# Second convolution gate and queries as seven block products per pair; modulation sum behind the first head's state products

### What does this kernel compute?

```python
mod = (jax.nn.silu(cond) @ w_mod + b_mod)[:, None, :]
sh1, sc1, g1, sh2, sc2, g2 = jnp.split(mod, 6, axis=-1)
h = rmsnorm(x, norm1_w) * (1 + sc1) + sh1
(u_in, gate_b, gate_c, q, k, v, g_out, lr_f, lr_b,
 gate_br_conv, gate_br_gla) = jnp.split(h @ w_in, points, axis=-1)
y_conv = gate_b * conv3_rows(gate_c * u_in, conv_w, conv_b, rows, row_len)
y_gla, s_f, s_b = gla_mixer(q, k, v, g_out, lr_f, lr_b, ...)   # q is scaled by 128 ** -0.5
merged = (jax.nn.sigmoid(gate_br_conv) * (y_conv @ w_br_conv)
          + jax.nn.sigmoid(gate_br_gla) * (y_gla @ w_br_gla))
x = x + g1 * (merged @ w_out)
...  # then a mixture of 64 experts, 8 per token, and a shared one
```

### What does the change do?

`gb` and `q` join the pairs that are done in seven block products. Their weight sums lie in buffers that are free that early. The sums of features move ahead of the low-rank decays. VectorE's factors (`tail_f`, `key_f`, `qry_f`, `cum` times `k` or `q`) and the modulation additions are ordered anew, and one modulation unit moves behind the second unit of `q` in the load list. The first head's scores come before the last two products of `go`, and the modulation sum comes behind the first head's state products (`up`) and half of its gate product. The deferred products `p3` and `p4` of the second pair of `gb` follow the first tile of `k`; those of `q` follow the first half of the first tile of `v`.

```diff
-    places = [("k", 0), ("k", 1), ("q", 0), ("q", 1), ("v", 1), ("go", 1), ("go", 1), ("go", 1),
+    places = [("k", 0), ("k", 1), ("q", 1), ("q", 1), ("v", 1), ("go", 1), ("go", 1), ("go", 1),
...
-PAIRS = [("go", 0), ("go", 1), ("gbc", 2), ("gbc", 3)] + [("gbg", i) for i in range(4)]
+PAIRS = [(name, i) for name in ("gb", "q", "go") for i in range(2)] + [("gbc", 2), ("gbc", 3)]
+PAIRS += [("gbg", i) for i in range(4)]
+GB, Q, GO, GATES = 0, 2, 4, 6
...
+def projection_jobs():
+    jobs = [("gc", c) for c in range(CT)] + block_products(GB) + block_products(GB + 1)
+    jobs += [("k", 0), ("p3", GB + 1), ("p4", GB + 1)] + [("k", c) for c in range(1, CT)]
+    jobs += block_products(Q) + block_products(Q + 1)
+    return jobs + [("v", 0), ("p3", Q + 1), ("p4", Q + 1), ("v", 1), ("v", 2)]
...
 def output_gate_jobs():
     jobs = []
     for d in range(2):
-        jobs += block_products(d) + [("kt", d, h) for h in range(NH)]
-    return jobs + [("p3", 1), ("p4", 1)]
+        jobs += block_products(GO + d) + [("kt", d, h) for h in range(NH)]
+    return jobs + [("sc", d, 0) for d in range(2)] + [("p3", GO + 1), ("p4", GO + 1)]
...
-    jobs += [("sc", d, 0) for d in range(2)]
-    jobs += [("mod", 1)]
     for h in range(NH):
         jobs += [("up", d, h) for d in range(2)]
-        jobs += [("gbc", h), ("o", h)]
+        jobs += [("gbc", h)] + [("mod", 1)] * (h == 0) + [("o", h)]
...
@@ VectorE, ahead of the scan of the decays
+            sum_weights(GB)
+            conv_input(0)
+            sum_weights(GB + 1)
+            conv_input(1)
...
@@ VectorE, behind the convolution
-            for d in range(2):
-                for n, f in enumerate((tail_f, key_f, qry_f, cum)):
-                    if d == 0 and n % 2 == 0:
-                        for k in (n, n + 1):
-                            add_modulation(dve, 1, k, link)
-                    dve.wait_ge(S["exp_ready"], 4 * d + n + 2)
-                    src, job = (kT, ("k", NH - 1)) if n < 2 else (qT, ("q", NH - 1))
-                    drained(dve, job)
-                    dve.tensor_tensor(f[:, d], f[:, d], src, ALU.mult).then_inc(S["fac_ready"], 1)
...
+            sum_weights(Q)
+            add_modulation(dve, 1, 0, link)
+            factor(0, 0)
+            factor(0, 1)
+            add_block("p2", "p1", Q, 0, 0)
+            sum_weights(Q + 1)
+            add_block("p5", "p7", Q, 1, 1)
+            add_modulation(dve, 1, 1, link)
+            add_block("p3", "p6", Q, 0, 1)
+            add_block("p2", "p1", Q + 1, 0, 0)
+            add_block("p5", "p7", Q + 1, 1, 1)
+            add_modulation(dve, 1, 2, link)
+            add_block("p3", "p6", Q + 1, 0, 1)
+            for d, n in ((0, 2), (0, 3), (1, 0), (1, 1), (1, 2), (1, 3)):
+                factor(d, n)
+            dve.wait_ge(S["fac_ready"], 8)
+            sum_weights(GO)
+            add_modulation(dve, 1, 3, link)
             add_modulation(dve, 1, 4, link)
-            sum_weights(1)
+            sum_weights(GO + 1)
...
```

More of the change, by code:

```diff
@@ L119, in plan_units @@
     return units
-PAIRS = [("go", 0), ("go", 1), ("gbc", 2), ("gbc", 3)] + [("gbg", i) for i in range(4)]
-GO_PAIRS = 2
+PAIRS = [(name, i) for name in ("gb", "q", "go") for i in range(2)] + [("gbc", 2), ("gbc", 3)]
+PAIRS += [("gbg", i) for i in range(4)]
+GB, Q, GO, GATES = 0, 2, 4, 6
 def pair_of(name, n):
@@ L130, in block_products @@
 def block_products(g):
-    last = [] if g in (0, GO_PAIRS) else [g - 1]
-    return ([("p1", g)] + [("oT", h) for h in range(NH) if g == GO_PAIRS + 1] + [("p5", g)] + [("p3", n) for n in last]
+    last = [] if g in (GB, Q, GO, GATES) else [g - 1]
+    return ([("p1", g)] + [("oT", h) for h in range(NH) if g == GATES + 1] + [("p5", g)] + [("p3", n) for n in last]
             + [("p6", g)] + [("p4", n) for n in last] + [("p2", g), ("p7", g)])
@@ L161, in plan_jobs @@
     jobs += [("z", d, h) for d in range(2) for h in range(NH)]
-    for name in ("gc", "gb", "k", "q"):
-        jobs += [(name, c) for c in range(CT)]
-    jobs += [("v", t) for t in range(NT)]
+    jobs += projection_jobs()
     jobs += output_gate_jobs()
-    jobs += [("sc", d, 0) for d in range(2)]
-    jobs += [("mod", 1)]
     for h in range(NH):
         jobs += [("up", d, h) for d in range(2)]
-        jobs += [("gbc", h), ("o", h)]
+        jobs += [("gbc", h)] + [("mod", 1)] * (h == 0) + [("o", h)]
         if h + 1 < NH:
             jobs += [("sc", d, h + 1) for d in range(2)]
-    for g in range(GO_PAIRS, len(PAIRS)):
+    for g in range(GATES, len(PAIRS)):
         jobs += block_products(g)
@@ L202, in program @@
     for g in range(len(PAIRS)):
[L203 to L207, removed]
+        first, second, third = {GB: (1, 2, 3), Q: (5, 0, 1)}.get(g, (4 + 2 * (g % 2), 5 + 2 * (g % 2), 1 if g == Q + 1 else 3))
+        block_bank.update({(name, g): first for name in ("p1", "p6", "p7", "p4")})
+        block_bank.update({(name, g): second for name in ("p5", "p3")})
+        block_bank["p2", g] = third
     apart = [("mod", 1), ("mod", 2)] + list(block_bank)
@@ L419, in program, with weight_sums @@
         feature_sums = at(a_sums, 4, 4, HALF)
-        weight_sums = [at(a_mix + 1536 * i, 3, 4, P) for i in range(2)]
+        def weight_sums(g, n):
+            early = (a_rms, a_gla)[g % 2]
+            return at(early if g < GO else a_mix + 1536 * (g % 2), 3, 4, P)[:, n]
         sem_names = ("mods_stored mods_spread sum_chain no_rows_ready rows_zeroed token_no_ready places_ready first_tile_summed spilled shared_done shared_folded cond_in strips_ready shared_in chosen_ready perm_ready order_ready vals_ready tokens_ready moe_done norm_w_in routed_ready final_sq final_sqrt final_ready mean_ready low_summed ssil_ready state_done out_done zeroed scale_ready norm2_in small_in x_in state_in wd_in lr_in mod_b_in router_in x_again_in "
@@ L510, in feature_block @@
             return hT[:, 4 * i:4 * i + 4, HALF * j:HALF * j + HALF]
-        gate_rows_of = {"go": y_gla, "gbc": g_conv, "gbg": g_gla}
+        block_scale = {"q": float(P) ** -0.5}
+        gate_rows_of = {"gb": gb_sb, "q": qT, "go": y_gla, "gbc": g_conv, "gbg": g_gla}
         def gate_block(g, i, j):
@@ L1231, in vector_part_a, with block_sum, sum_weights, add_block @@
             free(modulated(6, bank(("xT", 6))), ("xT", 6))
+            def block_sum(out, a, b, op=ALU.subtract):
+                link(dve.tensor_tensor(out, a, b, op))
+                dve.sem_inc(S["block_sums"], 1)
+            def sum_weights(g):
+                unit_arrived(dve, PAIRS[g])
+                if g >= 2:
+                    full(dve, ("p3", g - 2))
+                s1, s2, s4 = (weight_sums(g, n) for n in range(3))
+                block_sum(s1, weight_block(g, 1, 0), weight_block(g, 1, 1), ALU.add)
+                block_sum(s2, s1, weight_block(g, 0, 0))
+                block_sum(weight_block(g, 1, 0), weight_block(g, 0, 0), weight_block(g, 1, 0))
+                block_sum(s4, weight_block(g, 0, 1), s2)
+            def add_block(product, copied, g, i, j):
+                drained(dve, (copied, g))
+                full(dve, (product, g))
+                block = gate_block(g, i, j)
+                src = bank((product, g))[:, 0:HALF]
+                if PAIRS[g][0] in block_scale:
+                    ins = dve.scalar_tensor_tensor(out=block, in0=src, scalar=block_scale[PAIRS[g][0]], in1=block,
+                                                   op0=ALU.mult, op1=ALU.add)
+                else:
+                    ins = dve.tensor_tensor(block, block, src, ALU.add)
+                free(ins, (product, g))
+            def rows_complete(name, n):
+                for product in ("p2", "p3", "p4", "p5"):
+                    drained(dve, (product, pair_of(name, n)))
+            dve.wait_ge(S["features_ready"], 3)
+            for k in (0, 1, 2, 3, 6, 7):
+                drained(dve, ("xT", k))
+            t1, t2, t3, t4 = (feature_sums[:, n] for n in range(4))
+            block_sum(t1, feature_block(0, 1), feature_block(0, 0))
+            block_sum(t2, feature_block(1, 1), t1)
+            block_sum(t3, feature_block(1, 1), feature_block(0, 1))
+            block_sum(t4, feature_block(1, 0), t2)
             for name, dst in (("lrp", lr_part), ("lr", lrT)):
@@ L1242, in vector_part_a, with conv_input @@
             drained(dve, ("z", 1, NH - 1))
+            def conv_input(n):
+                job = ("gc", n)
+                full(dve, job)
+                drained(dve, ("u", n))
+                line = gated_u[:, n, :]
+                dve.tensor_tensor(line[:, 1:CTX + 1], bank(job)[:, 0:CTX], u_sb[:, n, 0:CTX], ALU.mult)
+                lat = line[:, CTX + 2:].rearrange("p (r t) -> p r t", t=GRID + 2)[:, :, 1:GRID + 1]
+                ins = dve.tensor_tensor(lat, bank(job)[:, CTX:TOK].rearrange("p (r t) -> p r t", t=GRID),
+                                        u_sb[:, n, CTX:TOK].rearrange("p (r t) -> p r t", t=GRID), ALU.mult)
+                free(ins, job)
```

(178 more changed lines are left out.)

### Where does the old version spend its time?

How to read it: one execution, slowest core, us unless ns; L and a number is a source line. 1 busy time by engine, 2 the same in 40 slices (tenths; PEclk the granted TensorE clock), 3 DMA queues, 4 the chain that set the end, 5 groups by cost and what they waited for, 6 DMA issues and landing times.

```text
span 937.0 us, 13929 instructions
## 1 busy us (share of the span) xinstructions
PE 897.1 (96%) x5263; PEld 516.7 (55%) x5263; DVE 453.4 (48%) x821; ACT 194.1 (21%) x337; POOL 90.1 (10%) x194
## 2 busy tenths in 40 slices
PE   5899999999999999999999999999998999899996
PEld 2455569879995687444444453545453545354532
DVE  4229969846788346444334433242333233323267
ACT  3150611313210013122121111121112121111111
POOL 3000000000000000312121111111111111111100
PEclk9999999999999999999999999999999999999999
DMA  9999354644568847899999999999999999999996
GB/s 345 356 400 358 118 199 135 210 148 135 195 218 307 325 192 275 327 412 420 420 419 420 420 420 421 420 421 420 420 420 422 420 421 420 421 421 422 415 417 244
DMA packets 84463, 321.35 MB, mean 343 GB/s; under 512 B 9690, under 2 KB 38542, under 8 KB 55465
## 3 DMA queue, kind: packets, MB, share of 16 engines
q1 hardware_dynamic: 70368, 289.43, 77.7%
q0 software_dynamic: 8640, 21.47, 5.9%
q10 hardware_dynamic: 5384, 9.51, 2.8%
HBM read 296.79 MB, written 33.59 MB: 353 GB/s over the span
## 4 chain that ended last, share of the span: by engine, by line
PE 86%; DMA 6%; DVE 3%; issue 2%; SPq 1%; ACT 1%; DVEq 0%; POOLq 0%; ACTq 0%
PE bank L685 25%; PE bank L714 13%; PE bank L2094 13%; PE bank L2199 7%; PE bank L671 5%; PE bank L2321 4%; PE bank L2306 4%; DMA arena<-expert_rows 3%; DMA arena<-in_w_mod_dram 2%; PE bank L2186 2%; PE bank L2349 2%; PE bank L665 2%; PE bank L638 2%; DVE arena L526 1%; PE bank L703 1%
## 5 line engine op out<-in xcount | busy, mean ns | idle before, releaser
L685 PE MATMUL bank<-arena 128*32 128x512 f32 (+2 forms) x1568 | 251.2, 598 | 6.7 <-issue 6.7
L685 PEld LDWEIGHTS bank<-arena 128*32 128x32 f32 (+2 forms) x1568 | 88.4, 122 | 164.2 <-issue 164.2
L714 PE MATMUL bank<-arena 128*32 128x512 f32 (+2 forms) x784 | 127.8, 595 | 4.4 <-issue 4.0
L2094 PE MATMUL bank<-arena 128*128 128x384 f32 x384 | 126.5, 487 | 2.4 <-ACT arena L1842 2.4
L2094 PEld LDWEIGHTS bank<-arena 128*128 128x128 f32 x384 | 71.9, 190 | 51.8 <-issue 4.4
L714 PEld LDWEIGHTS bank<-arena 128*32 128x32 f32 (+2 forms) x784 | 42.1, 121 | 67.1 <-issue 65.2
L719 DVE SCALAR_TENSOR_TENSOR arena<-bank,arena 128x512 f32<-128x512 f32 x35 | 26.3, 751 | 102.8 <-PE bank L714 102.6
L2199 PE MATMUL bank<-arena 128*128 128x192 f32 x448 | 74.0, 326 | 0.0
L2199 PEld LDWEIGHTS bank<-arena 128*128 128x128 f32 x448 | 72.8, 190 | 0.5 <-issue 0.2
L727 ACT ACTIVATE arena<-arena 128x1024 f32<-128x1024 f32 x35 | 40.2, 1148 | 157.8 <-DVE arena L723 154.1
L526 DVE SCALAR_TENSOR_TENSOR arena<-arena 128x2048 f32<-128x2048 f32 x28 | 64.6, 2348 | 3.2 <-DMA arena<-in_w_mod_dram 2.8
(11 more groups left out here) (270 smaller groups left out, 865.3 us busy)
## 6 DMA issues: line engine op xcount, KB each, us to landing
arena<-in_w_up_e_dram SPq DMA_DIRECT2D x64, 1024.0 KB, 29.2
arena<-in_w_down_e_dram SPq DMA_DIRECT2D x64, 1024.0 KB, 29.0
arena<-in_w_gate_e_dram SPq DMA_DIRECT2D x64, 1024.0 KB, 26.8
arena<-in_w_mod_dram SPq DMA_DIRECT2D x24, 1024.0 KB, 7.3
arena<-in_w_in_dram SPq DMA_DIRECT2D x22, 1024.0 KB, 8.0
expert_rows<-arena SPq DMA_DIRECT2D x6, 2048.0 KB, 22.2
arena<-expert_rows SPq DMA_DIRECT2D x12, 1024.0 KB, 23.2
arena<-in_w_out_dram SPq DMA_DIRECT2D x4, 1024.0 KB, 9.8
```

Source lines behind the costliest of these rows:

```text
L685: ins = pe.matmul(bank[off:off + width, :], x_T[:, k, off:off + width], w[:, :, k, :], start=(k == 0), stop=(k == KT - 1))
L714: ins = pe.matmul(banks[5 + i][off:off + width, :], actT_e[:, P * k + off:P * k + off + width], w[:, k, 512 * i:512 * i + 512], start=(k = ...
L2094: ins = pe.matmul(ps[:, 0:TOK], w[:, k, P * (n % 2):P * (n % 2) + P], hT[:, k, :], start=(k == 0), stop=(k == KT - 1))
```

### How fast was the old version?

| what | before |
|---|---|
| median of three runs | 939.05 us |
| profiled execution, its time / its span | 938.73 us / 937.0 us |
| TensorE busy, instructions | 897.1 us (96%), 5263 |
| VectorE busy, instructions | 453.4 us (48%), 821 |
| ScalarE busy, instructions | 194.1 us (21%), 337 |
| chain that ended last, by engine | PE 86%, DMA 6%, DVE 3%, issue 2% |
| mean granted TensorE clock | 0.994 |

### What was expected?

TensorE was taken to bound the stretch from first gate to output gates. Savings of 4.7 and 1.53 us, together 6.2, less about 3 us of waiting and 0.7 us of handovers, left 2.5 us: 936.5 us, range 932.8 to 939.6.

### What happened to the run time?

New time over old: 1.0036, so close to no change.

The changed kernel takes 942.68 us (median of 21 runs, 939.39 to 947.36) beside 939.2 us for the kernel before (21 runs, 938.0 to 940.59). The ratio is 1.0036, with a 95% interval from 1.0026 to 1.0046: slower by 3.5 us, outside the range given. Its runs also spread over 8 us, where those of before spread over 2.6 us.

The account below looks back on a forecast made before the run.

Parts of the forecast that it names:

- Seven block products save 1.18 us a pair: TensorE's projections: a pair of tiles takes 9.17 us instead of 10.35 us by columns; four pairs save 4.7 us.
- The wait of 1.53 us ahead of the modulation sum goes: TensorE ahead of the modulation sum: 3.7 us of other products then stand before it, so the 1.53 us wait goes.
- The first unit of the values waits for a slot of the ring: Values' load: slot free near 130 us, start near 135 us; TensorE, there at 131.6 us, waits about 3 us.
- Bank handovers: Result banks passed between the engines: may cost 0.7 us beyond the wait for the values.
- A wait costs its own length: TensorE's waits: counted at their own length, about 3 us and 0.7 us, with no slower work behind them.
- The strongest way to a slower time: Last output-gate unit: its late load and VectorE's queue stop TensorE another 5 us, about 941.5 us; chance of slower 0.13.
- The expert stage starts and ends earlier or later with TensorE: Expert stage: released by TensorE's own progress, it should start and end earlier by the 2.5 us gained.

### Why was the prediction wrong?

The prediction was 936.5 us, a gain of 2.5 us; the change cost 3.5 us. The main cause of the outcome is two waits of TensorE that VectorE's new order made, 3.39 us ahead of the values, for a load, and 3.16 us at the last transposes of the key tails (keys times a factor, transposed between the products of the output gate), for a result bank, and a lower clock at both, which made the work behind them 5.0 us longer in the profiled run. With the fourth modulation unit loaded behind the values instead of ahead of them, and the addition that empties that bank moved ahead of four weight sums, and nothing else changed, both went and the kernel took 935.47 us, 7.2 us less than the changed kernel and 3.5 us less than the kernel before.

Summed for the profiled run, a gain of 2.5 us had been forecast and a loss of 5.8 us came: 8.3 us apart, of which 5.0 us are the slower work, 2.9 us waits for result banks (3.6 us against the 0.7 us allowed) and 0.4 us the wait for the values. Without the slower work the waits of 7.0 us would cost 0.8 us more than the 6.2 us saved, by this sum, an estimate; the six quickest of the changed kernel's 21 runs, 939.39 to 940.31 us, lie about there.

- *Seven block products save 1.18 us a pair, 4.7 us in all.* This held on TensorE: the first pair of queries took 9.26 us, where 9.17 had been costed from the pairs already there. No run has the block products alone.
- *The wait of 1.53 us ahead of the modulation sum goes.* It held: with that move alone in the kernel before the time fell by 1.7 us.
- *The first unit of the values waits for a slot of the ring of load buffers that VectorE's second modulation frees, and TensorE stands about 3 us.* It held: the slot was free at 130.1 us (forecast near 130), the load landed at 135.7 (135) and the wait was 3.39 us. That it came so close is in part luck, as TensorE also arrived 0.8 us later than forecast, at 132.4 instead of 131.6. Loading the fourth modulation unit behind the values, with VectorE's work unchanged, removed this wait and 4.9 us.
- *Bank handovers, the waits of one engine until another has emptied or filled a result bank, cost 0.7 us more.* This is the step that failed: they cost 3.6 us. One handover among the queries took 0.47 us. The one that mattered was not looked for: the transposes of the fourth head's key tails use the bank that holds a product of the first output-gate pair, and the addition that empties it stood in VectorE's queue behind six factors (products with the keys or queries, 10.1 us), two modulations (9.4 us) and eight weight sums (6.4 us). It came at 171.29 us, where in the kernel before it had come at 165.68 us, and TensorE waited 3.16 us. Moving that one addition, 0.35 us long, ahead of four of the sums removed the wait and took the time to 940.02 us. The Trainium skill, "TensorE: Matmul & The Clock Gate", section "Architectural detail: the array is 16× 32×32, not 1× 128×128", calls VectorE's queue a strict FIFO; the trace agrees, as the addition waited its turn though its product had been there since about 166 us.
- *A wait costs its own length.* The sum assumed this silently, and it failed too. In the changed kernel's profile the granted clock fell to 0.50, the level of 1.2 GHz, at both waits, and the same products took 1.8 and 3.2 us longer. The Trainium skill, "TensorE: Matmul & The Clock Gate", section "HAM oscillation — how this bites in real kernels", describes products that start at the lower clock behind a wait for a DMA; here they did so behind the wait for VectorE, while behind the values' wait, which was for a DMA, they started at 1.00 and the clock was at 0.50 only 1.2 us later.
- *The strongest way to a slower time* was named as a late load of the last output-gate unit behind all the factors, 941.5 us. Its time came within 1.2 us and VectorE's queue was part of it, but by luck in part: of the 6.4 us lost at that place in the profiled run, 3.2 us were the lower clock, and the load was not the cause: it held VectorE up by 0.61 us, and with the list reordered so that it landed in time the key-tail wait was still 2.77 us.
- *The expert stage starts and ends earlier or later with TensorE.* It held within 2 us: the heads ran 6.0 us late, the first large products of the experts 7.2 us (403.37 against 396.19), and the span ended 5.3 us late.

With the two waits gone, 3.5 of the forecast saving of 6.2 us are left. Waits of 1.8 us for VectorE's additions explain most of the difference. In that kernel's profile another 1.1 us was lost ahead of the change's new waits: TensorE reached the queries at 117.06 us, against 115.95 in the changed kernel's profile, as 16 records near 26 us took 7.09 instead of 5.40 us at the lower clock. Together these give that profile's span, 3.3 us shorter than before. Open is how far this carries over to the other runs, and what the clock alone costs.

### What carries over to other kernels?

Work that is saved on the bounding engine and paid on another must be followed through the other's queue in order, down to each small operation that frees a result bank or a buffer slot, not only to the large ones. In a ring of buffers filled in list order, look at which engine frees the slot of each load; an item that is used late should not hold a slot whose next item is needed early. Price a wait of TensorE of some 3 us above its own length, since slower products can follow it (here 1.8 and 3.2 us).

### What was not expected of the hardware?

The lower clock follows waits of nearly the same length in one execution and not in another. Behind the values' wait, 16 records took 5.38 us after 3.39 us of waiting in the changed kernel, but 3.69 us after 3.14 us with the fourth modulation moved ahead of the factors, and after 3.07 us with the bank's addition moved ahead of the weight sums, at a granted clock of 1.00. With the load list alone reordered, a wait of 2.77 us at the key tails was followed by a mean clock of 0.67 over the next 5.1 us. It also came behind a wait of 2.4 us: near 25 us in the kernel, ahead of any wait that the change made, all seven profiles have the same wait of 2.43 or 2.44 us for ScalarE, and the 16 records behind it took 5.40 us in four of them and 7.09 us, with a clock down to 0.50, in the other three.

This fits the 8 us over which the changed kernel's runs spread, against 1.6 us (934.94 to 936.55) for the five runs of the variant without the two waits. It also fits the mean granted clock of the changed kernel's runs: 0.992 to 0.997 in the six under 941 us, 0.985 and 0.987 in the two above 946 us. No run changed the clock by itself.
